# Convolutions two tiles behind their input, the group norm of VectorE in pairs between tiles, and four PSUM banks in one turn

## The edit

The convolution of a tile is issued two tiles behind its input, where it was one. The weight ring follows, since it is made from the same function. The two bank counters become one: projections and convolutions take turns at banks 0 to 3 in the order of issue. In step 2 of a chunk, VectorE did the eight group-norm parts of the chunk before (`dve_norm`, L1650) with a tile after the third and the sixth; now it does a tile and two parts, three times, and in step 3 a tile, the last two parts and a tile ahead of the mask.

```diff
-        self.conv = 0
...
     def p2_mm(self):
         self.mm2 += 1
-        return (self.mm2 - 1) % 2
+        return (self.mm2 - 1) % 4
 
     def p2_conv(self):
-        self.conv += 1
-        return 2 + (self.conv - 1) % 2
+        return self.p2_mm()
...
 def conv_after(idx):
 
-    if 1 <= idx <= 16:
-        return ("b", idx - 1)
-    if idx > 16 and idx % 2 == 0:
-        return ("x", idx // 2 - 1)
+    if 2 <= idx <= 17:
+        return ("b", idx - 2)
+    if idx > 18 and idx % 2 == 1:
+        return ("x", (idx - 3) // 2)
     return None
...
         elif u == 2:
-            for g in range(8 if n > 0 else 0):
-                dve_norm(n - 1, g)
-                if g % 3 == 2:
-                    tile()
+            for g in range(0, 6, 2):
+                tile()
+                if n > 0:
+                    dve_norm(n - 1, g)
+                    dve_norm(n - 1, g + 1)
         elif u == 3:
+            tile()
+            if n > 0:
+                dve_norm(n - 1, 6)
+                dve_norm(n - 1, 7)
             tile()
             dve_mask(n, 0)
```

## The program it belongs to

```python
def mamba2_mixer(h, conv_state, ssm_state, w_in, conv_w, conv_b, dt_bias, a_log, d_skip, norm_g, w_out):
    zxbcdt = h @ w_in
    z = zxbcdt[..., :D_INNER]                       # D_INNER = 2048
    xbc = zxbcdt[..., D_INNER:D_INNER + CONV_DIM]   # CONV_DIM = 4096
    dt_raw = zxbcdt[..., D_INNER + CONV_DIM:]
    xp = jnp.concatenate([conv_state.astype(xbc.dtype), xbc], axis=1)
    conv = conv_b + xp[:, 0:l] * conv_w[0]
    for k in range(1, CONV_W):                      # CONV_W = 4
        conv = conv + xp[:, k:k + l] * conv_w[k]
    xbc_c = jax.nn.silu(conv)
    ...
    y, new_ssm = ssd_scan(xs, dt, a, bm, cm, ssm_state)      # chunks of 128 tokens
    y = y + xs.astype(jnp.float32) * d_skip.astype(jnp.float32)[:, None]
    y = y.reshape(bsz, l, D_INNER).astype(h.dtype) * jax.nn.silu(z)
    yg = rms_norm(y.reshape(bsz, l, SSM_GROUPS, D_INNER // SSM_GROUPS), norm_g.reshape(SSM_GROUPS, -1))
    out = yg.reshape(bsz, l, D_INNER) @ w_out
    return out, new_conv, new_ssm.astype(ssm_state.dtype)
```

## The kernel as it stood

| | |
|---|---|
| three runs | 3087.14, 3288.94, 3411.33 us |
| profiled execution | 3093.28 us |
| its span (slowest core, and all) | 3092.2 us (3068.6 to 3092.2) |
| busy over the span | PE 79%, DVE 46%, ACT 37%, POOL 22% |
| 1350 to 2100 us: busy of 750 us | PE 595.9, DVE 423.1, ACT 381.1, POOL 361.9 |
| the same stretch: granted clock, DMA share | 0.91 to 0.97, 0.53 to 0.58 |

### One profiled run, no edit

One profiled execution on the slowest core, in us unless ns is written; L12 is line 12 of the kernel. 1 busy time (PEld: TensorE's weight loads), 2 busy tenths in 40 slices (PEclk: granted clock), 3 DMA queues, 4 the chain that ended last, 5 costly groups with the idle time before them and its releaser, 6 DMA issues.

```text
span 3092.2 us, 49394 instructions; the slowest of 8 cores (3068.6 to 3092.2 us)
## 1 busy us (share of the span) xinstructions
PE 2457.6 (79%) x17279; PEld 1571.7 (51%) x17324; DVE 1409.1 (46%) x2477; ACT 1135.6 (37%) x1922; POOL 694.4 (22%) x515
## 2 busy tenths in 40 slices
PE   2899899666989998878878778786663349996998
PEld 0365555323656665555646556564542225663665
DVE  0663431156744122655565555556774324314422
ACT  1522430253243133654554644545431234204311
POOL 0100000000000000644554544445444500000000
PEclk9999999877989999999999999998886669997999
DMA  9479263895636568356555555555557563334331
GB/s 239 102 205 155 77 123 109 162 196 109 89 91 141 133 203 275 131 167 198 184 187 171 176 178 179 194 167 167 163 201 225 218 143 55 69 69 143 70 68 55
DMA packets 132596, 463.06 MB, mean 150 GB/s; under 512 B 11251, under 2 KB 60147, under 8 KB 109443
## 3 DMA queue, kind: packets, MB, share of 16 engines
q1 hardware_dynamic: 113334, 318.62, 31.9%
q0 software_dynamic: 19024, 141.29, 23.9%
HBM read 521.62 MB, written 72.93 MB: 192 GB/s over the span
## 4 chain that ended last, share of the span: by engine, by line
PE 60%; DMA 12%; DVE 9%; issue 8%; ACT 8%; SPq 1%; POOL 1%; DVEq 0%; ACTq 0%; POOLq 0%
PE bank L915 15%; PE bank L925 14%; PE bank L1269 5%; PE bank L1327 4%; PE bank L843 4%; PE bank L1488 3%; PE bank L896 3%; DMA sb_arena<-wsc 3%; PE bank L788 2%; DMA sb_arena<-xsc 2%; PE bank L1299 2%; PE bank L1283 2%; PE bank L1309 2%; DMA ssm_s<-sb_arena 1%; DMA sb_arena<-w_ada 1%
## 5 line engine op out<-in xcount | busy, mean ns | idle before, releaser
L915 PE MATMUL bank<-sb_arena 128*128 128x384 bf16 (+1 forms) x3072 | 504.3, 326 | 48.9 <-ACT sb_arena L725 25.3
L925 PE MATMUL bank<-sb_arena 128*128 128x384 bf16 (+1 forms) x3072 | 486.3, 317 | 2.1 <-DMA sb_arena<-w_all 1.9
L915 PEld LDWEIGHTS bank<-sb_arena 128*128 128x128 bf16 x3072 | 306.5, 100 | 245.7 <-issue 79.5
L925 PEld LDWEIGHTS bank<-sb_arena 128*128 128x128 bf16 x3072 | 300.1, 98 | 173.7 <-issue 2.8
L950 DVE SCALAR_TENSOR_TENSOR sb_arena<-bank,sb_arena 128x384 bf16<-128x384 f32 (+1 forms) x384 | 204.2, 535 | 308.0 <-ACT sb_arena L938 308.0
L525 POOL DMA_DIRECT2D sb_arena<-w_all x88 | 49.6, 565 | 1294.2 <-PE bank L915 630.3
L685 ACT ACTIVATE sb_arena<-sb_arena 128x384 bf16<-128x384 f32 (+1 forms) x240 | 112.1, 501 | 606.1 <-DVE sb_arena L769 460.6
L1269 PE MATMUL bank<-sb_arena 128*128 128x259 bf16 (+1 forms) x2304 | 297.1, 276 | 46.9 <-ACT sb_arena L1353 18.2
L769 DVE SCALAR_TENSOR_TENSOR sb_arena<-bank,sb_modT,sb_arena 128x384 f32<-128x384 f32 x144 | 82.2, 573 | 448.4 <-PE bank L925 382.0
L938 ACT ACTIVATE sb_arena<-bank 128x384 f32<-128x384 f32 (+1 forms) x384 | 180.1, 471 | 280.3 <-PE bank L915 276.0
L1269 PEld LDWEIGHTS bank<-sb_arena 128*128 128x128 bf16 x2304 | 218.1, 100 | 119.0 <-issue 82.5
(11 more groups left out here) (167 smaller groups left out, 3580.3 us busy)
## 6 DMA issues: line engine op xcount, KB each, us to landing
sb_arena<-wsc SPq DMA_DIRECT2D x360, 512.0 KB, 6.2
sb_arena<-w_all POOLq DMA_DIRECT2D x88, 1024.0 KB, 12.2
sb_arena<-w_ada SPq DMA_DIRECT2D x48, 1024.0 KB, 11.5
wsc<-w_all POOLq DMA_DIRECT2D x20, 1024.0 KB, 15.7
sb_arena<-sst SPq DMA_DIRECT2D x16, 1024.0 KB, 5.5
ssm_s<-sb_arena POOLq DMA_DIRECT2D x16, 1024.0 KB, 4.8
sb_arena<-xsc SPq DMA_DIRECT2D x9, 1024.0 KB, 9.6
xsc<-sb_arena POOLq DMA_DIRECT2D x8, 1024.0 KB, 8.4
```

The lines of the kernel that those rows point to most:

```text
L915: i = P.matmul(banks[bk][:, 0:tok(u)], lhsT=held[k][:, j % 4, kc, :], rhs=h_s[u % 3][:, kc, 0:tok(u)], start=(kc == 0), stop=(kc == KC - 1))
L925: i = P.matmul(banks[bk][:, 0:tok(u)], lhsT=held[c][:, kc, :], rhs=hid_s[u % 3][:, kc, 0:tok(u)], start=(kc == 0), stop=(kc == 31))
```

## Timing with the edit

New time over old: 0.9691, so faster.

| | before | after |
|---|---|---|
| executions compared, us | 3087.14, 3095.1 | 2992.03, 2995.98 (profiled), 2997.89, 2996.28 |
| all executions, median us | 3192.02 | 2996.93 |
| ratio, 95% interval | | 0.9691 [0.9664, 0.9718] |
| span of the profiled execution | 3092.2 us | 2994.9 us |
| first to last start of a `j` matmul (L1269, after L1267) | 1146.5 to 2269.7 us | 1149.1 to 2181.2 us |

The kernel became 3.1% faster, about 95 us of 3091. Some executions of every kernel here ran with a group of four cores at a lower clock; all ratios, and the times beside them, leave these out, which is why a ratio isn't the quotient of the medians. TensorE does the same work, and the stretch of phase 2 that holds the `j` tiles shrank from 1123.2 to 1032.1 us: 91 us, nearly the whole gain.

The account below looks back on a forecast made before the run. Phase 2 was taken as bound by TensorE in its fixed order. 65 us from copies and 28 from banks make 93 gone, 18 come back, net 75 off 3093.3 us: about 3018 us, range 2965 to 3080.

Parts of the forecast that it names:

- the copy behind the norm parts: Phase 2: TensorE's largest wait, 83.3 us in 1000 us, for the copy a convolution needs, held behind three norm parts on VectorE.
- one more tile of slack for each copy: Phase 2 convolutions: this slack, with at most two norm parts between copies, takes some 65 of the 83.3 us.
- the bank term: Phase 2 output and input tiles: one turn of four banks removes most of 21.6 and 17.8 us, say 28 us.
- what comes back: Phase 2: TensorE reaches the scan's products sooner and meets weight loads, masks and transposes of the normed tile; 18 us, an estimate.
- the wait behind the silu of the convolutions: Phase 2 (L1337): 24.3 us that stays, since a convolution still reuses the bank of the one two before it.
- The rival: Phase 2: the recurrence from y to the transposes sets a chunk's pace, weight ring without slack; slower, about 3110 us.

## Afterwards

### Why the prediction found the side and missed the shares

**The main cause.** The change gained 95 us of 3091 (ratio 0.9691) because it took out two groups of waits of TensorE in the Mamba-2 phase. First, VectorE no longer holds the copy of a projected tile (from its PSUM bank to a bfloat16 tile) behind a block of group-norm parts: this new order of VectorE alone gained 43 us (ratio 0.9862), and taking it out of the whole change lost 49. Second, with the four banks in one turn, input and output tiles no longer wait for the bank of the tile two before: alone this gained 36 us (0.9883), and taking it out of the whole change lost 68. Both together, with the convolutions at their old distance, took 3003.2 us (one execution), against 3091 before and 2992 to 2998 with all three parts; 43 and 36 add up to 79 of these 88, so the two groups are nearly independent. The third part, the distance of two tiles, is worth about 8 us there, with no interval.

**Right: where the time was.** The forecast read that TensorE bounds the phase in its fixed order, that its largest wait is for the copy behind the norm parts (83.3 us in 1000), and that the work stays the same. After the change that wait is 17.8 us between 1250 and 2160 us, TensorE's busy time is 2446.5 against 2457.6 us, and the stretch of the phase is 91 us shorter.

**Wrong: one more tile of slack for each copy.** The forecast let the greater distance and the pairs take 65 us between them, the distance named first. The waits for copies did fall by that much, 65.5 us, but a wait that the distance takes away is for the most part not time gained. With the distance alone the kernel took 3095.3 to 3105.3 us, 9 us more than before (ratio 1.0030, interval 1.0016 to 1.0044). The slack was given at one reader of the copy only. The end of the copy has a second effect that TensorE waits for: it frees the bank, and in a turn of two the projection two places on needs that bank. The `dt` product then stood for 5.39 us where the convolution had stood for 6.25. The Trainium skill says of such gaps, in Perfetto Trace Analysis, section Optimization Strategy, that the same gap repeating on the engine that should be saturated can mean that there isn't enough PSUM for the next tile; the trace of this run agrees, since the gap came at `dt` seven times, 38.0 us in all. Even with four banks in one turn, the distance without the new order of VectorE left 61.9 us of waits for copies (32.1 and 29.8), up to 5.2 us each. With both other parts in place the distance took 49 us off the waits for the copies of prompt and sample tiles, and 41 of them came back: 20 behind the silu of the convolutions, 11 behind the state update and 10 for weights.

**Wrong: the size of the bank term.** The forecast gave 28 us to the bank turn, from two waits: output tiles behind the residual (21.6 us) and input tiles behind the silu of z (17.8 us). It left out a third of the same kind, input tiles behind the residual (12.5 us); of these 51.9 us, 2.3 are left after the change. The turn gained 36 us alone and 68 us as the last part, and most of that difference comes from the distance. Beside the new order alone the turn is worth some 45 us (from 0.9862 to the one execution of 3003.2 us), beside the distance alone 55 (from 1.0030 to 0.9851). The greater distance costs 9 to 15 us while the turns are two of two banks, and gives 8 to 10 with one turn of four; only the 9 has an interval clear of zero, so that the turn decides the sign is likely and not shown.

**Wrong: what comes back.** The forecast let 18 us come back, and let the wait behind the silu of the convolutions stay as it was (a convolution waits until ScalarE has read the bank that it takes). From 1250 us on, 46 us came back: 10 behind that silu (24.3 to 33.9), 12 for weights in all rows (20.0 to 31.9), 11 for the state update in both rows (9.5 to 20.2), and 14 in smaller ones, the transposes' wait for the norm parts with 5.5 among them. The silu and the state update belong to the distance: in all six kernels with distance two the silu wait is 33 to 37 us and the second state product's wait for the state update 17 to 20, in the four with distance one 16 to 26 and 3 to 5. Why the distance has this price no run shows.

**Luck in the net.** The forecast was 93 us gone and 18 back, 75 us in all. Of the waits from 1250 us on, 128 us went (65.5 for the copies of prompt tiles, 49.6 for the banks, 13.3 for the copies of the sample tiles, which the forecast did not list) and 46 came back, 82 us in all. What was left out on either side nearly cancelled. So the time of 2996.9 us lies within the range of 2965 to 3080, 21 us under the likeliest value, for reasons that are only in part those given. The 3018 us was reckoned from the profiled 3093.3 us; beside 3288.94 us, the middle one of the three times listed for the kernel before, it would be a fall of 8.2%, where the measured fall is 3.1%.

**Why the order of VectorE matters, in halves.** It has two parts. With pairs, but each pair ahead of its tile, 33 us of the gain were lost (ratio 0.9799), and VectorE's idle time in front of the norm parts went from 13.3 to 33.1 us: VectorE works in order, so while it waits for the reciprocal root it blocks the copy behind, and TensorE's waits for these copies went from 20.8 to 49.7 us. With the leading copy but groups of three, some 18 us were lost in two executions (3012.3 and 3015.9 us); that number has a wide interval (0.9695 to 0.9947), so its size stays open.

**The rival.** The strongest rival was a recurrence from y through the norm to the transposes that sets the pace whatever TensorE does, so that the wait only changes its name, at 3110 us. For the whole change it is ruled out: the phase got 91 us shorter with the operations of that recurrence unchanged. The distance alone did end as that rival foresaw, the wait under another name and the kernel at about 3100 us, but for another reason, the turn of two banks: with the turn or the order changed beside it the time fell.

### What to carry to other kernels

When a consumer is moved further behind its producer, list everything that waits for the producer's reader: if the buffers' turn is no deeper than the new distance, the wait moves to whoever takes the next buffer, and the time stays. Look first at the engine in front of the wait: a ready, short operation behind a blocked or long one can be moved ahead, and the new order of VectorE was worth 43 us alone where the greater distance alone cost 9. A pool of buffers that all work shares can be worth more than two fixed halves, and the more so when a distance has grown (36 us alone, 55 beside the distance, 68 beside both other parts). A wait that is gone from a list is not yet time gained: compare the sums of all waits, since 41 of the 49 us that the distance took off the copies stood in other rows afterwards.

### What the runs showed of the hardware

The eight norm parts are the same operation on 128x256, but they don't take the same time. Over the kernel before they took 465 ns at the least, 473 in the median and 6777 at the most. The timeline of the kernel before around one block:

```profile
1749.40 1.89 POOL L1667 TENSOR_TENSOR sb_arena<-sb_cst,sb_arena 128x1024 f32<-128x1024 f32 x1
1749.74 5.91 DVE L1650 SCALAR_TENSOR_TENSOR sb_arena<-sb_arena 128x256 bf16<-128x256 f32 x3 [2.85 <-ACT sb_arena L1575]
1751.25 4.12 POOL L1687 TENSOR_TENSOR sb_arena<-sb_arena 128x1024 bf16<-128x1024 bf16 x2
1755.91 1.26 DVE L1650 SCALAR_TENSOR_TENSOR sb_arena<-sb_arena 128x256 bf16<-128x256 f32 x3
```

Three parts took 5.91 us while three GpSimd operations ran, and the next three 1.26 us once GpSimd was still. So the block's first group is about 1.8 to 2.0 us for each part (5.38 us for three in another block), not 0.4. That this is what made three parts too long for TensorE to run past is argued and not shown: no run had the parts without GpSimd beside them. The Trainium skill, in SBUF — State Buffer, section SBUF: two separate sides, describes the port pair that VectorE and GpSimd share as an exclusive lock, which a VectorE operation with two SBUF inputs takes against a GpSimd operation that reads SBUF; the trace agrees, since here the parts went at about the pace of the GpSimd operations beside them (1.89 and 2.06 us each). In the kernel after, the mean of the parts in phase 2 rose from 1025 to 1239 ns. In one block of that kernel, at 1652 us, four parts, in pairs of 3.03 and 3.81 us, ran beside GpSimd operations, where it had been three. What that costs was not measured by a run of its own.
